# A decoder step's front and prompt scan: decay matrices by quarters, early loads, head-channel matrix moved

**Profile.** How to read it: one execution, slowest core, us unless ns; L and a number is a source line. 1 busy time by engine, 2 the same in 40 slices (tenths; PEclk the granted TensorE clock), 3 DMA queues, 4 the chain that set the end, 5 groups by cost and what they waited for, 6 DMA issues and landing times.

```text
span 3029.8 us, 36068 instructions
## 1 busy us (share of the span) xinstructions
PE 2449.7 (81%) x11431; PEld 1643.9 (54%) x11431; DVE 2056.9 (68%) x4001; ACT 888.1 (29%) x3560; POOL 1374.8 (45%) x1165
## 2 busy tenths in 40 slices
PE   4898996864998997886999989989999889854423
PEld 1898996763445563444655546555566556532110
DVE  3564786774451011597878878887888778886897
ACT  2231001213341000213443435444444445330110
POOL 0211231100000000286768767776778667765675
PEclk7899998987999998998999999999999999976656
DMA  4333675427005741799979899998989899989998
GB/s 147 100 92 112 186 222 131 115 71 214 13 5 157 235 141 64 255 399 395 338 267 382 333 343 351 333 377 293 366 323 387 289 399 329 384 283 395 354 358 312
DMA packets 371979, 776.16 MB, mean 256 GB/s; under 512 B 47057, under 2 KB 178130, under 8 KB 371753
## 3 DMA queue, kind: packets, MB, share of 16 engines
q0 software_dynamic: 154144, 562.17, 50.2%
q1 hardware_dynamic: 196666, 187.06, 19.5%
q10 hardware_dynamic: 20980, 24.63, 2.5%
HBM read 744.46 MB, written 29.50 MB: 255 GB/s over the span
## 4 chain that ended last, share of the span: by engine, by line
PE 27%; issue 11%; DMA 7%; DVE 6%; POOL 4%; another core or an unknown queue 3%; ACT 2%; SPq 0%; POOLq 0%; DVEq 0%; ACTq 0%
PE mix_pair L2068 19%; DMA mix_u<-in_peer_u,mix_ids 5%; PE mix_pair L2036 3%; DVE mix_u L2515 2%; POOL mix_v L2010 2%; DVE mix_acc L2420 2%; POOL mix_u L2001 2%; PE mix_pair L2083 2%; PE mix_pair L2052 1%; ACT mix_pair L2267 1%; PE mix_pair L2070 1%; DMA chs_keys<-in_peer_keys 1%; PE mix_pair L2091 1%; PE mix_pair L2043 0%
## 5 line engine op out<-in xcount | busy, mean ns | idle before, releaser
L2068 PE MATMUL mix_pair<-pag_wx,pag_ckvT 128*128 128x384 f32 (+3 forms) x3072 | 991.3, 470 | 50.4 <-ACT mix_raw L2269 19.6
L2068 PEld LDWEIGHTS mix_pair<-pag_wx,pag_ckvT 128*128 128x128 f32 x3072 | 575.8, 195 | 356.2 <-issue 82.7
L2010 POOL DMA_INDIRECT mix_v<-in_peer_v,mix_ids x512 | 645.5, 1261 | 250.3 <-issue 160.7
L2515 DVE CUSTOM_DVE_ANT_0 mix_u<-mix_u,mix_h 128x1024 f32<-128x1024 f32 x512 | 622.6, 1216 | 163.3 <-DMA mix_u<-in_peer_u,mix_ids 133.4
L2001 POOL DMA_INDIRECT mix_u<-in_peer_u,mix_ids x512 | 589.5, 1151 | 294.5 <-issue 144.5
L2420 DVE SCALAR_TENSOR_TENSOR mix_acc<-mix_v,mix_coef,mix_acc 128x1024 f32<-128x1024 f32 x449 | 574.8, 1280 | 0.3 <-issue 0.3
L2267 ACT ACTIVATE mix_pair<-mix_pair 128x128 f32<-128x128 f32 x1024 | 269.0, 263 | 469.7 <-PE mix_pair L2068 272.8
L2083 PE MATMUL mix_pair<-mix_v,mix_diag 128*128 128x512 f32 x236 | 132.0, 688 | 113.0 <-ACT mix_diag L2284 79.4
L1984 POOL IOTA mix_count_i<- 128x16 int32 x1 | 0.1, 136 | 451.7 <-POOLq L88 451.7
L2267 ACT ACTIVATION_READ_ACCUMULATOR mix_pair<-mix_pair 128x1 f32 x1024 | 191.3, 187 | 0.0
L354 PE MATMUL stp_ps<-inp_h_hi,stp_w_hi 128*128 128x260 f32 x512 | 148.7, 290 | 17.8 <-DVE stp_w_lo L348 17.8
(11 more groups left out here) (497 smaller groups left out, 4056.5 us busy)
## 6 DMA issues: line engine op xcount, KB each, us to landing
pag_ckv<-in_cache_ckv SPq DMA_DIRECT2D x128, 256.0 KB
stp_w<-in_w_in SPq DMA_DIRECT2D x32, 512.0 KB
mrg_w_ada<-in_w_ada SPq DMA_DIRECT2D x8, 2048.0 KB, 8.6
cnv_w<-in_w_in SPq DMA_DIRECT2D x26, 512.0 KB, 3.7
keep_proj<-stp_out ACTq DMA_DIRECT2D x32, 260.0 KB, 2.6
ada_w_ada<-in_w_ada SPq DMA_DIRECT2D x4, 2048.0 KB, 11.4
stp_st<-in_state_ssm POOLq DMA_DIRECT2D x8, 1024.0 KB
out_ssm_s<-stp_st POOLq DMA_DIRECT2D x8, 1024.0 KB, 7.0
```

The source lines that it names most:

```text
L2010: pool.indirect_dma_start(v[:, y % VR, :], None, v_rows, bass.IndirectOffsetOnAxis(at, 0)).then_inc(v_in[y % VR], 16)
L2068: last = pe.matmul(to, ckvT[:, g % 2, k, :], wx[:, k, lo:hi], start=(k == 0), stop=(k == KL - 1))
L2515: dve.tensor_tensor_reduce(u[:, r, :], u[:, r, :], h2[:, t % 2, :], 1.0, 0.0, ALU.mult, ALU.add, dots[:, t % 2, slot:slot + 1]).then_inc(u ...
```

**Timings so far.**

- Median of 3 runs: 3039.85 us (3031.12 to 3052.65)
- The profiled execution's own time: 3031.91 us
- Its span: 3029.8 us
- Conditioning, modulated rows: 3 to 38 us, 38 to 74 us
- Head-channel matrix: 74 to 80 us
- Convolution, sample's scan: 80 to 247 us, 247 to 477 us
- Prompt's scan: 477 to 700 us
- Attention, merge, experts: 700 to 3030 us

**Computes.**

```python
ada = (c @ lp['w_ada'] + lp['b_ada'])[:, None, :]
h = rms_norm(x, lp['g_mix']) * (1 + sc1) + sh1
proj = h @ lp['w_in']
# causal convolution of width 4 over 3072 channels, then silu
# the scan, for each block of 128 tokens, 32 heads in 4 groups:
acs = jnp.cumsum(dtc * a_gr, axis=1)
seg = acs[:, :, None] - acs[:, None, :]
decay = jnp.exp(jnp.where(causal[None, :, :, None, None], seg, -jnp.inf))
cb = jnp.einsum('bign,bjgn->bijg', cc, bc)
w = cb[..., None] * decay * dtc[:, None]
y_diag = jnp.einsum('bijgr,bjgrp->bigrp', w, xc)
y_off = jnp.einsum('bign,bgrpn->bigrp', cc, h) * jnp.exp(acs)[..., None]
```

**Modification.** Six edits. (1) The loads of the rows x and of the held convolution tensors move into `conditioning`, on SP ahead of group 2 of `w_ada`; SP waits for them at that block's end. The held tensors now land in a part of `S["x"]` that the convolution overwrites later, and their own tile is gone. (2) In `modulated`, ScalarE no longer waits for x, and VectorE waits for the gain only ahead of its second pass. (3) The block `head_channels` is gone; GpSimd fills `spread` behind the last of the convolution's casts. (4) TensorE no longer waits for the held tensors at the convolution's start. (5) In the scan, `ce` is loaded in four quarters of eight heads, each with a semaphore of its own; for blocks 1 to 3, quarter q is issued when TensorE has finished quarter q of the block before. (6) VectorE makes `seg` quarter by quarter, ScalarE exponentiates `seg` and `ce` in four instructions each, and VectorE waits for each quarter apart.

```diff
             for j in range(NG):
+                if j == 2:
+                    for to, of in ahead:
+                        sp.dma_start(to, of).then_inc(ahead_in, 16)
                 ada.load(sp, j)
+            sp.wait_ge(ahead_in, 16 * len(ahead))
...
-            for dst, src in load:
-                sp.dma_start(dst, src).then_inc(x_in, 16)
...
-            act.wait_ge(x_in, 16 * len(load)) if load else None
...
-            dve.wait_ge(gain_in, 16)
             dve.wait_ge(spread, 1)
             dve.tensor_copy(add_p[:, :].rearrange("p (c n) -> p c n", c=2), psB[:, 0:2, :])
+            dve.wait_ge(gain_in, 16)
...
-            sp.dma_start(held[0:NR, :], A["state_conv"].rearrange("l b w c -> (l b w) c")).then_inc(held_in, 16)
-            sp.dma_start(held[NR:NR + CW, :], A["conv_w"].rearrange("l w c -> (l w) c")).then_inc(held_in, 16)
-            sp.dma_start(held[NR + CW:NP, :], A["conv_b"]).then_inc(held_in, 16)
...
             for c in range(KC + 2):
                 round_weights(pool, w, w_hi, w_in, multiplied, rounded, c)
+            pool.memset(K["spread"][:, :], 1.0).then_inc(spread, 1)
+            pool.wait_ge(spread, 1)
...
-            pe.wait_ge(held_in, 48)
...
-            sp.dma_start(ce[:, :, :], acs_all[:, :, 0:P].to_broadcast([P, SH, P])).then_inc(read_in, 16)
+            for q in range(4):
+                sp.dma_start(heads_of(ce, q), acs_all[:, q * HP:(q + 1) * HP, 0:P].to_broadcast([P, HP, P])).then_inc(read_in[q], 16)
...
-                act.wait_ge(seg_made, c + 1)
-                act.activation(seg[:, :, :], seg[:, :, :], ACT.Exp).then_inc(decayed, 1)
+                for q in range(4):
+                    act.wait_ge(seg_made, 4 * c + q + 1)
+                    act.activation(heads_of(seg, q), heads_of(seg, q), ACT.Exp).then_inc(decayed, 1)
...
-                act.activation(ce[:, :, :], ce[:, :, :], ACT.Exp).then_inc(exped, 1)
+                for q in range(4):
+                    act.activation(heads_of(ce, q), heads_of(ce, q), ACT.Exp).then_inc(exped, 1)
...
-                    act.wait_ge(summed, 4 * c + 4)
-                    act.dma_start(ce[:, :, :], acs_all[:, :, (c + 1) * P:(c + 2) * P].to_broadcast([P, SH, P])).then_inc(read_in, 16)
+                    for q in range(4):
+                        act.wait_ge(summed, 4 * c + q + 1)
+                        act.dma_start(heads_of(ce, q), acs_all[:, q * HP:(q + 1) * HP, (c + 1) * P:(c + 2) * P].to_broadcast([P, HP, P])).then_inc(read_in[q], 16)
...
-                dve.wait_ge(decayed, c + 1)
                 for q in range(4):
+                    dve.wait_ge(decayed, 4 * c + q + 1)
```

More of the change, by code:

```diff
@@ L189, in add, with conditioning @@
         dve.tensor_tensor(out, ps[0:TS + 1, :], self.bias[:, j % 2, :], ALU.add).then_inc(self.added, 1)
-def conditioning(nc, A, K):
+def conditioning(nc, A, K, ahead):
     with ExitStack() as ctx:
@@ L200, in conditioning @@
         NG = 2 * D // ADA_GROUP
+        ahead_in = m.sem("ahead_in")
         ada = AdaWeights(nc, m, A, K, [ADA_GROUP * j for j in range(NG)], 2)
@@ L239, in _, with modulated @@
                 ada.add(dve, j, psB[:, j % 2, :], K["ada"][:, j * ADA_GROUP:(j + 1) * ADA_GROUP])
-def modulated(nc, K, tag, load, x, gain, shift_at, scale_at, out, outT, prompt=True, samples=True):
+def modulated(nc, K, tag, x, gain, shift_at, scale_at, out, outT, prompt=True, samples=True):
     NP = TT if prompt else 0
@@ L929, with convolution @@
 LAST = CW - 1 + TS
-def convolution(nc, A, K, S, h_hi, h_lo, proj, outs):
+def convolution(nc, A, K, S, h_hi, h_lo, proj, outs, held):
     with ExitStack() as ctx:
```

54 lines of the change are left out of this document (24 added, 30 removed).

**Predicted.** The load of `ce` binds the scan's loop, no engine being full. Terms 36.1 + 6.0 + 3.8 + 1.2 = 47.1 us, off the median 3039.85, give 2993 us, range 2972 to 3014.

**After the run.** The kernel now needs 1.8% less time.

The changed kernel took 2988.14 us, median of ten runs (2966.1 to 3017.2), against 3038.74 us for ten runs of the kernel before beside it: a ratio of 0.9818, with a 95% interval from 0.9779 to 0.9857. The ratio leaves out the slow runs, those over 1.5% above the fastest of their kernel (here two of the changed one), and so lies a little under the 0.9833 of the medians. The forecast was 2993 (2972 to 3014), faster, a ratio of 0.9845. The profiled execution's span is 2977.0 us, 52.8 less than before.

The account below looks back on a forecast made before the run.

Parts of the forecast that it names:

- The scan, term 36.1: Prompt's scan: quarter loads remove waits for `ce` and the exponential, 36.1 us; Y is TensorE's first output product of a block.
- Rivals A and B: Scan: quarters land slowly, gain 29, 3011 (A, 0.12); each quarter costs its own trip, 65 lost, 3094 (B, 0.03).
- My estimate by it: Scan: by the skill's fixed part, last quarter lands at Y + 26.9, costing 0.8 us per block, 2.4 in all.
- TensorE binding (C): Scan: TensorE's order adds 3 us of waits, periods 45 not 41.9, scan gains 27, total 3002; chance 0.08.
- The matrix, term 6.0: Front: head-channel matrix's block goes, GpSimd does its work behind its last convolution cast; 6.0 us, bound 5 to 6.1.
- Rows early, term 5.9 - 4.7 = 1.2: Front: normalising starts 5.9 us earlier, group 3 of `w_ada` lands 4.7 later; net 1.2, bound -0.5 to 2.9.
- The convolution's start, term 3.8: Convolution: products wait only for the first low part, 4.5 us gained, less clock loss; 3.8, bound 3.1 to 4.5.
- If the rise comes as late after the products' start as it came after the transposes' start: Convolution's start: TensorE's clock rise comes later, up to 2.8 us more run at half, 1.4 us lost.
- Rival D: Front gives nothing but the matrix, gain 42, 2998; chance 0.74 together with the forecast.

Follow-up runs that it names:

- experiment 3: Changed kernel, but all four quarter loads of `ce` issued together when the whole output is done; scan 194.9 us, 8.4 more than the changed kernel's.
- experiment 5: Changed kernel, but `ce` loaded whole when the whole output is done, `seg` and exponentials still by quarters; 2998.9 us beside 3001.8 before, scan 215.3 us.
- experiment 12: Changed kernel with the head-channel matrix back in its own block ahead of the convolution; 2962.8 us beside 2994.5 for the kernel before.
- Experiments 8 and 10: Changed kernel, early loads behind group 3 of `w_ada`, waited for by ScalarE at `modulated`'s start; 2951.5 us (0.9826 of before) and, repeated, 2940.35 us (0.9818).
- experiment 7: Changed kernel, but TensorE makes the held tensors' 24 transposes behind the first low part of the weights; convolution 166.2 us, 3.5 more than changed.
- experiment 9: The changed kernel again, same program on another chip; 2952.09 us, 0.9878 of the kernel before.

**Why the prediction was right, step by step.**

**The scan, term 36.1, measured 36.4.** Block 0 gave 7.4 where 7.1 was taken. The first period came at 41.73 (41.9 forecast). The second was 39.38 for two reasons. With TensorE at full clock (0.45 us for four output products, 0.70 a block earlier) the wait for the growth fell from 1.79 to 0.21; that gain I had at zero. And in the last block, which has no chunk left to cast, eight weightings took 2.19 us and not 2.97. This second one is no gain over the kernel before, which has it too (2.18); my sum, which takes the waits off the blocks as they were, had it in. VectorE, changed kernel, then the kernel before:

```profile
570.27 2.97 DVE L1259 SCALAR_TENSOR_TENSOR scn_seg<-scn_seg,frt_dt_tok,scn_cb 128x128 f32<-128x128 f32 x8
...
610.43 2.19 DVE L1259 SCALAR_TENSOR_TENSOR scn_seg<-scn_seg,frt_dt_tok,scn_cb 128x128 f32<-128x128 f32 x8
```

```profile
664.12 2.18 DVE L1268 SCALAR_TENSOR_TENSOR scn_seg<-scn_seg,frt_dt_tok,scn_cb 128x128 f32<-128x128 f32 x8
```

Against that stands a stretch in block 0 mostly at half clock (share 0.54 from 495.7 to 502.5), where VectorE waited 2.9 us for the growth, 1.7 before. I had bounded such a gain at 3 us; gain and loss nearly cancelled. That the sum was met to 0.3 us is luck: the scan as changed lies between 183.6 and 188.2 us, a gain of 34.7 to 39.3. The mechanism is not luck. The wait for `ce` goes whole in blocks 1 to 3, and the margin is the one worked out: the last quarter was wanted near Y + 26.0 (26.1 forecast) and landed at Y + 21.0 (20.9 forecast).

**How the quarters land.** Rivals A and B asked for 5.9 us or more between quarters; in the changed kernel they landed 3.7 to 4.0 us apart, where I had 4.6. Four issued together landed 18.6 us after the first was issued (experiment 3), and the whole took 18.9; the DMA issues of experiment 5:

```profile
scn_ce<-keep_acs ACTq DMA_DIRECT2D x3, 2048.0 KB, 18.9
```

So four quarters in a row cost no more than the whole; a quarter costs its share. The Trainium skill ("DMA: Bandwidth & Descriptors", Anatomy of one DMA) gives about 2.0 us fixed for each DMA plus its bytes at 436 GB/s, a fit for DMAs that GpSimd issues; these are ScalarE's. My estimate by it, 6 us more for four in a row and 2.4 us lost in all, does not agree with these rows. The loads of `scn_w` in the changed kernel, 525 to 570 us, answer to the earlier trace rows:

```profile
DMA to landing us min/median/max: 3.9/5.1/11.0
```

A chunk of weights beside `ce` lands in 11.0 us at most there (12.1 over the whole scan, 17.5 before). VectorE waits for rounded weights three times, 9.0, 0.9 and 1.0 us, all at the start and in block 0 (9.1 and 0.9 before), and never in blocks 1 to 3, for which my sum had put nothing.

**TensorE binding (C)** did not decide: it idles 2 us or more ahead of every output.

**The matrix, term 6.0**: 6.0 by experiment 12.

**Rows early, term 5.9 - 4.7 = 1.2**: conditioning ended 5.3 later, the part behind it is 12.5 - 6.0 = 6.5 shorter, net 1.3. Both parts were too small by 0.6, and in the difference it went out. In the eight profiles of this front the net lies between -1.2 and 3.5 us, 1.1 in the mean, so this term's direction is right on average and its closeness is luck. Experiments 8 and 10 show that most of the cost could be avoided: there the two stages take 66.0 and 65.8 us together, 3.8 and 4.0 less than in the changed kernel.

**The convolution's start, term 3.8, measured 6.4 (4.3 to 6.2 in the other kernels with this front, experiment 7 apart): this term was mis-sized.** The step that failed is "If the rise comes as late after the products' start as it came after the transposes' start". Into the block, the first product came at 11.6 us before and 6.1 now: 5.5 gained and not 4.5, because the first chunk was being cast 3.8 us after its issue, 4.7 before. That it came sooner because no loads of held tensors follow it is likely and not shown. This part is firm: the first product stands 5.9 to 6.9 us into the block in all eleven profiles. And 2.9 us of products ran at half clock, not 4.9: the gap of 3.4 us behind the transposes did not undo the clock's rise, and 1.0 us was gained where I put 0.7 of loss. The two make 6.5. But the gain by the clock is this profile's. In experiment 9, the same program, 5.2 us of products ran at half, and 2.9 to 5.7 in the eleven; the largest is 0.8 over the 4.9 before, a loss of 0.4, so my 0.7 came in none of them. The bound of 3.1 to 4.5 was too narrow, ten of the eleven lie above it. Rival D, no gain in the front but the matrix, is out: in the seven profiles of this front (experiment 7 apart) its three stages give 4.1 to 9.4 us beside the 6.0 of the matrix, where my terms have 5.0.

**The sample's scan, no term, 3.1 us less**: experiment 9, the same program, has it at 229.0, and in the thirteen profiles other than the changed kernel's it lies between 227.6 and 229.0. The kernel before shows a 6.8 us stretch there at a clock share of 0.55, from 302.4 to 309.2; the changed kernel's profile has none, and experiment 9's has one (0.83 from 285 to 295, 0.66 from 295 to 300). It isn't the change's doing. So 3.1 of the 52.8 us are this profile's, and 49.7 against my 47.1 is the fair comparison, with a few us either way by what the scan and the front move. The median fell by 50.6.

**What to carry to other kernels.**

A wait for one large load that is read piece by piece is worth splitting along the reader's own loop (20.5 of the 36.4 us here); compare the last piece's landing with the moment the reader wants it. Place a wait for an early load at its first reader, not at the end of the block that issued it, where a barrier makes everybody wait. Before an operation is given to an idle engine, look at what queues behind it there. And take a stage's length from several profiles before a difference of 2 or 3 us in it is explained.
